# Attention of eight heads in one stage, with transposed values, interleaved projections and denominators carried by DMA

## The edit

The two attention stages of a layer become one over eight heads. V of all heads is projected first (tiles of 512 columns), together with K and Q of heads 0 and 1; K and Q of each next pair of heads are projected in pieces of three, three and two matmuls between the key tiles. The square of the QK norm moves from ScalarE to GpSimd, on a copy that VectorE takes out of the bank. K is no longer padded: scores contract over 64 rows. Cached keys are done 1024 queries at a time. In the values product V is the stationary operand and the probabilities move, so the result is already transposed and the denominators lie in one row; they are gathered by DMA onto 128 partitions, inverted, written to DRAM and read back onto 64 partitions. The ring of probabilities has 4 places where it had 8, the bias table one buffer loaded in three parts where it had two. The sixteen slabs go to set places (`MOD_SLOTS`).

```diff
+    BUFS = ("Y6", "Y7", "K1", "K2")
+    VTILES = (3, 3, 3, 3, 3, 1, 0, 0)
+    MOD_SLOTS = (("Y6", -1, 5), ("Y7", -1, 6), ("Y6", 0, 1), ("Y7", 0, 2), ("Y6", 0, 4), ("Y7", 0, 6), ("Y7", 1, 1),
+                 ("K1", 1, 3), ("Y7", 1, 4), ("K1", 1, 6), ("Y7", 1, 7), ("K1", 2, 1), ("K2", 2, 3), ("K1", 2, 5),
+                 ("K2", 2, 6), ("K1", 2, 7))
-    def attn_phase(l, hh):
+    def attn_phase(l):
...
+        def group_at(p, off):
+            q = p - 2 - off
+            c, n = divmod(q, 40)
+            return (c + 1, n // 4) if 0 <= c < 3 and n % 4 == 0 and n < 32 else None
...
+            def piece(h, j, b):
+                r0, r1 = WINDOWS[j]
+                a, z = max(r0, 8 * b), min(r1, 8 * b + 8)
+                return pe.matmul(OUT[b % 2][0:mrows(h), (a - 8 * b) * 64:(z - 8 * b) * 64],
+                                 lhsT=vcols(Vaug[:, j, h // 2, :], h),
+                                 rhs=PT[:, (h * 16 + j) % NP, (a - r0) * 64:(z - r0) * 64], start=False,
+                                 stop=(j == LASTJ[b]))
...
+            for n in range(8):
+                for _ in range(VTILES[n]):
+                    vtile(i)
+                    i += 1
+                if n >= 1:
+                    ssum(n - 1)
+                    slab(-1, n, n - 1)
+                item(n, 0, 8)
+            ssum(7)
+            scores(0)
+            for p in range(NPOS + 2):
+                if p + 1 < NPOS:
+                    scores(p + 1)
+                if p >= 2 and T[p - 2][0] == "w":
+                    values(T[p - 2][1], T[p - 2][2])
+                g = group_at(p, 0)
+                if g:
+                    slab(g[0] - 1, g[1], g[0] * 8 + g[1] - 2 if g[1] >= 1 else g[0] * 8 - 1)
+                for st, (k0, k1) in enumerate(((0, 3), (3, 6), (6, 8))):
+                    g = group_at(p, st)
+                    if g:
+                        item(g[0] * 8 + g[1], k0, k1)
+                g = group_at(p, 6)
+                if g:
+                    ssum(g[0] * 8 + g[1])
...
+            for p in range(NPOS + 14):
+                if p < NPOS and T[p][0] == "w":
+                    bias_mul(T[p][1], T[p][2])
+                if p - 1 in DONE:
+                    unload(*DONE[p - 1])
...
+                g = group_at(p, 2)
+                if g:
+                    take(g[0] * 8 + g[1])
+                if p - 5 in DONE:
+                    h, b = DONE[p - 5]
+                    invert(h * 4 + b)
+                g = group_at(p, 7)
+                if g:
+                    nrm(g[0] * 8 + g[1])
+                if p - 13 in DONE:
+                    h, b = DONE[p - 13]
+                    finish(h * 4 + b)
...
+            for c in range(1, 4):
+                for n in range(8):
+                    square(c * 8 + n)
+                    slab_loads(c - 1, n)
+                    if n % 2:
+                        scale(c * 8 + n - 1)
...
+            def gather(m):
...
+                sp_dma(den[m % 4][:, :], yu[m % 4][row:row + 1, :].rearrange("o (p i) -> o p i", i=4), f"den{m % 2}", l, m)
+            def spread(m):
+                sp.wait_ge(*at("rden", l, m))
+                sp_dma(rdram[l, m].rearrange("(p i) -> p i", i=4), rden[m % 4][:, :], "rdst", l, m)
+            def fetch(m):
...
+                sp_dma(rb[m % 2][rowsof(h), :], rdram[l, m].partition_broadcast(64), f"rb{m % 2}", l, m)
```

More of the change, by code:

```diff
@@ L232, in prefetch @@
         elif kind == "attn":
[L233 to L236, removed]
+            pool.dma_start(out=wv[:, :, :], in_=rows(w_in[l], 0, D, 2048, 2560)).then_inc(*dsig("wnext", "attn", l))
+            for part in range(2):
+                c0 = 1024 + (1 - part) * 512
+                pool.dma_start(out=wkq0[:, :, part * 128:(part + 1) * 128],
+                               in_=rows(w_in[l], 0, D, c0, c0 + 128)).then_inc(*dsig("wkq0", l, 0))
         elif kind == "hyena":
@@ L1168, in dve_attn @@
-        def dve_attn():
-            for i in (14, 15):
-                dve.wait_ge(*at(f"vout{i % 2}", *K, i))
-            dve.wait_ge(*at("vaug", *K, 15))
-            dve.wait_ge(*at("qkn", *K, 15))
-            dve.wait_ge(*at("kcT", *K))
-            dve.memset(PT[:, :, 0:64], 0.0)
-            def bias_mul(s):
-                hl, j = divmod(s, 16)
+            rstd(7)
+            for p in range(NPOS):
+                kind, h, x = T[p]
+                act.wait_ge(*at("score", l, p))
+                if kind == "c":
+                    if x >= 2:
+                        act.wait_ge(*at("cpv", l, h, 1))
+                    elif h >= 1:
+                        act.wait_ge(*at("cpv", l, h - 1, 3))
+                    act.activation(out=PTc[:, x % 2, :], in_=PAIR[p % 2][:, :], func=AF.Exp,
+                                   scale=0.125).then_inc(*sig("prob", l, p))
+                else:
+                    s = h * 16 + x
+                    w = (WINDOWS[x][1] - WINDOWS[x][0]) * 64
+                    if s >= NP:
+                        act.wait_ge(*at("pv", l, s - NP))
+                    act.activation(out=PT[:, s % NP, 0:w], in_=PAIR[p % 2][:, 0:w], func=AF.Exp,
+                                   scale=0.125).then_inc(*sig("prob", l, p))
+                g = group_at(p, 6)
+                if g:
+                    rstd(g[0] * 8 + g[1])
@@ new lines, in dve_attn, with take, nrm, slab_out @@
+        def dve_attn():
+            def take(q):
+                dve.wait_ge(*at("qkmm", l, q))
+                if q >= 3:
+                    if (q - 3) % 2 == 0:
+                        dve.wait_ge(*at(f"kout{q % 3}", l, q - 3))
+                        dve.wait_ge(*at("ktz", l, (q - 3) // 2))
+                    else:
+                        dve.wait_ge(*at("qkn", l, q - 3))
+                dve.tensor_copy(out=raw[q % 3][:, :], in_=MM).then_inc(*sig("evict", l, "qk", q))
+            def nrm(q):
+                c, n = divmod(q, 8)
+                dve.wait_ge(*at("qkrs", l, q))
+                if n % 2:
+                    if q in (17, 25):
+                        dve.wait_ge(*at("slab", l, max(8 + x for x, s in enumerate(MOD_SLOTS) if s[0] == ("Y6", "Y7")[c - 2])))
+                    dve.tensor_tensor(out=yT[:, 4 + c, blk(n // 2)], in0=raw[q % 3][:, :], in1=rs[q % 2][:, :],
+                                      op=ALU.mult).then_inc(*sig("qkn", l, q))
+                else:
+                    dve.scalar_tensor_tensor(out=raw[q % 3][:, :], in0=raw[q % 3][:, :], scalar=gk, in1=rs[q % 2][:, :],
+                                             op0=ALU.mult, op1=ALU.mult).then_inc(*sig("qkn", l, q))
+            def slab_out(ph, g):
+                sl = SLAB_AT.get((ph, g))
+                if sl is not None:
+                    dve.wait_ge(*at("slab", l, sl))
+                    dve.tensor_tensor(out=modv[:, l, 2 * sl:2 * sl + 2], in0=SS[:, 0:2],
+                                      in1=sm(l * PL + C_BMOD + 2 * sl, 2), op=ALU.add).then_inc(*sig("evict", l, "slab", sl))
+            def va(i):
+                dve.wait_ge(*at("vf", l, i))
+                o, v = Vaug[:, i, :, :], vf[i % 2][:, :].rearrange("p (c h f) -> p c h f", c=4, h=2)
+                dve.tensor_copy(out=o[:, :, 0:64], in_=v[:, :, 0, :])
+                dve.tensor_copy(out=o[:, :, 96:160], in_=v[:, :, 1, :]).then_inc(*sig("vaug", l, i))
+            def bias_mul(h, j):
@@ L1205, in out @@
-            def out(n):
-                c, g = divmod(n, 4)
-                dve.wait_ge(*at("ytr", *K, n))
-                dve.tensor_copy(out=yT[:, ysl + c, blk(g)], in_=psT[:, 0:512]).then_inc(*sig("yat", *K, n))
-            for s in range(68):
-                if s < 64:
-                    bias_mul(s)
-                if s >= 3:
-                    hl, j = divmod(s - 3, 16)
-                    if 15 in done_at[j] and s - 3 < 64:
-                        norm(hl, 3)
-                    elif s - 3 < 64:
-                        for i in done_at[j]:
-                            if i % 4 == 3:
-                                norm(hl, i // 4)
-                if 37 <= s < 53 and (s - 37) % 4 == 0:
-                    out((s - 37) // 4)
@@ L1238, in attn_phase @@
-        dve_proj()
-        pool_proj()
-        sp_proj()
-        pool.wait_ge(*at("vmm", *K, 15))
-        pool.wait_ge(*at("qkmm", *K, 15))
-        if hh == 0:
-            prefetch("attn", l, 1)
-        else:
-            prefetch("hyena", l)
-        for sl in range(sl0, sl0 + len(steps)):
-            load_slab(slabs, l, sl, sl0)
+                if j in (0, 4, 12):
+                    dve.wait_ge(*at(f"ebt{(0, 4, 12).index(j)}", l, h))
+                dve.wait_ge(*at("prob", l, pos[("w", h, j)]))
@@ new lines, in bias_mul, with unload @@
+                s = h * 16 + j
+                o = PT[:, s % NP, 0:(r1 - r0) * 64]
+                dve.tensor_tensor(out=o, in0=o, in1=ebt[:, a0:a0 + r1 - r0, :].rearrange("p a k -> p (a k)"),
+                                  op=ALU.mult).then_inc(*sig("biased", l, s))
```

(169 more changed lines are left out.)

457 lines of the change are left out of this document (168 added, 289 removed).

## The computation

```python
q = rms_norm(u_q.reshape(B, L, NA_HEADS, NA_HEAD_DIM), q_norm_g)     # 8 heads of 64
k = rms_norm(u_k.reshape(B, L, NA_HEADS, NA_HEAD_DIM), k_norm_g)
v = u_v.reshape(B, L, NA_HEADS, NA_HEAD_DIM)
# latent queries: one softmax over their 8 x 16 neighbourhood and all 256 cached keys
s_nb = jnp.einsum('brchd,brikhd->bhrcik', qg, kg) * scale + bias[None]
s_ctx = jnp.einsum('brchd,bkhd->bhrck', qg, k_ctx) * scale
p = jax.nn.softmax(jnp.concatenate([s_nb, s_ctx], axis=-1), axis=-1)
o = einsum(p_nb, vg) + einsum(p_ctx, v_ctx)
```

## Baseline

| | |
|---|---|
| median of 3 runs | 2478.88 us (2474.47 to 2717.62) |
| profiled execution, its own time | 2477.89 us |
| its span, slowest core | 2476.3 us (cores 2450.3 to 2476.3) |
| granted clock, cores | 0.916 to 0.923 |
| busy: PE, DVE, ACT, POOL | 84%, 42%, 38%, 31% |
| chain that ended last: PE, DMA, DVE, ACT | 62%, 11%, 8%, 7% |
| `slab<-w_mod` on that chain | 6% of the span |

### Profiler output for the unedited kernel

The page is one execution under the profiler, slowest core; times in us unless marked ns, Lnnn a source line. Parts: engine busy times, 40 slices in busy tenths (PEclk is TensorE's granted clock), DMA queues, the critical chain, the costliest instruction groups (busy, mean ns, idle before and its releaser), DMA issues.

```text
span 2476.3 us, 37979 instructions; the slowest of 8 cores (2450.3 to 2476.3 us)
## 1 busy us (share of the span) xinstructions
PE 2085.7 (84%) x12464; PEld 1046.4 (42%) x12464; DVE 1040.6 (42%) x1670; ACT 938.9 (38%) x1528; POOL 773.5 (31%) x762
## 2 busy tenths in 40 slices
PE   4587978696857888999999786787777789999999
PEld 1132354454434533444444363544345334444444
DVE  4534653444556943203031523534587451221303
ACT  3244367667611036232313546676501162112120
POOL 1023537051024613251514044240065304233240
PEclk7598989798879999999999888988899899999999
DMA  9678454927174560745240048554374502222213
GB/s 197 139 221 245 129 115 118 135 83 124 26 185 134 166 94 7 142 84 139 51 99 1 1 100 137 100 118 78 81 234 143 104 1 35 35 39 40 43 17 136
DMA packets 207891, 252.39 MB, mean 102 GB/s; under 512 B 11158, under 2 KB 160951, under 8 KB 206263
## 3 DMA queue, kind: packets, MB, share of 16 engines
q0 software_dynamic: 105056, 75.32, 22.4%
q1 hardware_dynamic: 98040, 143.20, 18.5%
q10 hardware_dynamic: 4608, 31.46, 3.9%
HBM read 267.58 MB, written 57.67 MB: 131 GB/s over the span
## 4 chain that ended last, share of the span: by engine, by line
PE 62%; DMA 11%; DVE 8%; issue 7%; ACT 7%; POOL 2%; POOLq 1%; SPq 1%; ACTq 0%; DVEq 0%
PE ps L1720 17%; PE ps L1705 17%; DMA slab<-w_mod 6%; PE ps L925 4%; PE ps L1692 4%; PE ps L1329 4%; PE ps L480 3%; PE ps L940 2%; PE ps L1446 1%; DMA oddt<-oddt 1%; PE ps L805 1%; POOLq L225 1%; ACT hT L350 1%; DMA ebx<-biasbank 1%; PE ps L1084 1%
## 5 line engine op out<-in xcount | busy, mean ns | idle before, releaser
L1780 DVE SCALAR_TENSOR_TENSOR xT<-ps,modv,xT 128x512 f32<-128x512 f32 x256 | 192.2, 751 | 662.4 <-PE ps L1720 662.4
L1705 PE MATMUL ps<-hT,wr 128*128 128x512 bf16 x2048 | 449.1, 382 | 17.4 <-ACT rl L1748 17.4
L1720 PE MATMUL ps<-yT,wr 128*128 128x512 bf16 x2048 | 444.1, 379 | 0.0
L1817 POOL TENSOR_TENSOR yT<-rl 128x512 bf16<-128x512 bf16 x256 | 265.2, 1038 | 321.9 <-ACT rl L1748 321.7
L1748 ACT ACTIVATE rl<-ps 128x512 bf16<-128x512 f32 x256 | 152.4, 597 | 489.7 <-PE ps L1705 478.8
L1705 PEld LDWEIGHTS ps<-hT,wr 128*128 128x128 bf16 x2048 | 200.9, 98 | 262.8 <-issue 25.7
L1720 PEld LDWEIGHTS ps<-yT,wr 128*128 128x128 bf16 x2048 | 200.1, 98 | 240.7
L1165 ACT ACTIVATE PT<-ps 128x576 bf16<-128x576 f32 (+7 forms) x256 | 156.3, 637 | 44.2 <-PE ps L1084 41.3
L1185 DVE TENSOR_TENSOR PT<-PT,ebt 128x576 bf16<-128x576 bf16 (+7 forms) x256 | 112.7, 449 | 142.6 <-ACT PT L1165 140.0
L925 PE MATMUL ps<-hT,wnext 128*128 128x512 bf16 x512 | 126.8, 392 | 7.0 <-POOLq L225 2.7
L1692 PE MATMUL ps<-yT,wo 128*128 128x512 bf16 x512 | 117.1, 391 | 17.3 <-POOLq L225 17.3
(11 more groups left out here) (181 smaller groups left out, 3063.9 us busy)
## 6 DMA issues: line engine op xcount, KB each, us to landing
slab<-w_mod POOLq DMA_DIRECT2D x40, 512.0 KB, 12.5
fr<-fwdE SPq DMA_DIRECT2D x64, 256.0 KB, 4.4
kb<-khat SPq DMA_DIRECT2D x64, 256.0 KB, 3.7
fr<-invE SPq DMA_DIRECT2D x64, 256.0 KB, 3.8
wr<-w_up POOLq DMA_DIRECT2D x16, 1024.0 KB, 10.5
wr<-w_down POOLq DMA_DIRECT2D x16, 1024.0 KB, 8.7
ebx<-biasbank ACTq DMA_DIRECT2D x16, 960.0 KB, 9.4
etab<-ebx ACTq DMA_DIRECT2D x16, 960.0 KB, 7.0
```

Of the source, the lines that this page charges most:

```text
L1705: m = pe.matmul(BANK[n % 4], lhsT=ring[r % 4][:, k, (fc % 4) * 128:(fc % 4 + 1) * 128], rhs=hT[:, k, blk(b)], start=(k == 0), stop=(k == 7))
L1720: m = pe.matmul(BANK[n % 4], lhsT=ring[r % 4][:, fc, (dc % 4) * 128:(dc % 4 + 1) * 128], rhs=actT[:, fc, blk(b)], start=(fc == 0), stop=(f ...
L1780: dve.scalar_tensor_tensor(out=xT[:, dc, blk(b)], in0=BANK[n % 4], scalar=modv[:, l, 40 + dc:41 + dc], in1=xT[:, dc, blk(b)], op0=ALU.mult ...
L1817: pool.tensor_tensor(out=actT[:, fc, blk(b)], in0=rl[n % 2][:, :], in1=rl[n % 2][:, :], op=ALU.mult).then_inc(*sig("sqr", l, fg, n))
```

## On the chip

New time over old: 1.0965, so slower.

The kernel became slower: 2720.99 us median (2702.88 to 2792.99, 4 runs; 2714.84 without the slowest) against 2476.89 us for the kernel before on the same chip, a ratio of 1.0965 with a 95% interval of 1.0884 to 1.1045. The forecast was 2447 us.

A forecast was written before the change was run, and what follows sets the result against it. Three nearly balanced engines going in order were to bound attention: start 52, loop 188 and end 10 us make 250 against 266 us a layer, 32 us saved in all, giving 2447 us, range 2385 to 2525.

The forecast's parts named there:

- the term of the loop: Attention loop of a layer: 160 places in 188 us, with TensorE needing about 190 us of a layer at full clock.
- The term for the end: End of each attention stage: the last denominators' three DMAs in a row and the barrier, 10 us.
- The way to the other side: Loop: denominators' DMAs queue behind slabs, stopping TensorE 1.5 us a block; kernel 2540 us; slower by over 2%: 0.16.
- Slab waits: Attention: 17 us loop starts and part of later slab waits go; reloads some four places before use leave five or six stalls.
- ScalarE and VectorE: Attention, per layer: ScalarE loses the squares, from 178 to about 155 us; VectorE rises from 116 to about 160 us.
- The start: Start of each attention stage, projecting V and the first pair of heads: 52 us.

## Review

### Why the prediction was wrong

The forecast was 2447 us, from 250 us for an attention stage against 266 us before. A stage took 388 us on the slowest core, and the kernel 2721 us, a ratio of 1.0965 (1.0884 to 1.1045).

**The cause.** Two things that the change brought made the stage slower, and together they are about 167 of some 239 us over the kernel before (2480 us on the chips of the runs named here, where the ratio puts the changed kernel at 2719 us, 2699 to 2739). One is the way of the denominators: gather by DMA, reciprocal, store to DRAM, read back. With all of it left out the changed kernel took 2631 us, 88 us less. The other is that the scores contract over 64 rows of the array where they had 128, half of them zeros. On the kernel before, this alone cost 83 us (2563 us, ratio 1.0333, 1.0313 to 1.0353) and put the granted clock of its attention loops from about 0.81 to 0.50. With the chain left out and all matmuls of the loop on the whole array, rows and columns, the changed kernel took 2552 us, another 79 us less; how much of these is the rows and how much the columns of the values product was not parted in that kernel.

**The step that failed** was the term of the loop: 160 places in 188 us, built on "that engine needs about 190 us of a layer at full clock". The loop took 300 us. TensorE was busy for 292 us of a stage at a mean clock of 0.72; in the last 87 us of the loop, where no projections ran between the scores, the clock was 0.56. The amount of work was near enough: with the chain out and the whole array in use TensorE was busy for 218 us of a stage, at clocks of 0.83 to 0.96, which is an estimated 200 us at full clock. What failed was the clock. Of the stretches before only the projections, on 128 rows, came near the full one (0.96), and the loops had 0.82 and 0.80. The diff said that K is no longer padded, and the forecast gave that no price at all. The Trainium skill, "TensorE: Matmul & The Clock Gate", section "What's actually happening", names the same two levels, 1.2 and 2.4 GHz, and has the gate follow how busy TensorE has been. The two levels agree with these traces; busy time in the trace alone doesn't explain them, since a loop 86% busy on 64 rows ran at 1.2 GHz throughout and one 66% busy on 128 rows ran at 0.96 of 2.4 GHz.

**The term for the end** was mis-sized too: three DMAs in a row and the barrier were put at 10 us. TensorE stood idle for 18.3 and 18.5 us at the end of the two stages, for three stores of reciprocals one after another and a last read back; without the chain it was 3.9 us in each. That is 29 of the chain's 88 us.

**The way to the other side** was named: the denominators' DMAs queue, VectorE waits in order, 1.5 us at each of the 64 blocks of the kernel, 2540 us. The size came close, for 88 us over 64 blocks is 1.4 us, but partly by luck: 29 of them are not paid by the block but at the two ends. The mechanism was right for a part. What the trace shows is not slab traffic first but the sync queue's own wait: it stood for 107 us of a stage until stores had landed, before it issued the read back, and could not issue the next gather. With the reciprocal, the store, the read back and the multiply placed two to five places later that wait fell to 9 us and the kernel took 2671 us; with the same DMAs and no waits between them it took 2673 us. The other half, about 42 us over the run without the DMAs, stays when nothing waits inside the chain: 19 us of it at the two ends, 8 us as longer waits for slabs (seven of the sixteen 512 KB slabs landed in 10.6 us and not 6.8), and 15 us that were not traced. The chance of 0.16 for all that is slower by over 2% was far too small: the changed kernel leaves two places between a store and its read back, 2.4 us at the forecast's 1.2 us a place, and the store took 4.8 us to land.

**Slab waits** were to go in part, with five or six short stalls left. They went for the larger part: TensorE waited once, 5.9 us, for a slab in layer 0's attention where it had waited 24.9 us. The gain was there, and hidden.

**ScalarE and VectorE** were put at about 155 and 160 us of a stage and had 159 and 152. They were near, and neither engine was over half busy in the changed kernel's loop.

**The start** was put at 52 us and took 70. It streams as many columns as one projection stretch before, which took 54, K tail included. The chain of waits shows where the rest is, in the last items, which have one V tile (the sixth) or none (the seventh and eighth) beside them:

```profile
424.43 3.45 PE ps L978 x8
...
429.01 1.04 POOL sq L1266
...
431.14 0.70 ACT rs L1112
...
432.80 3.45 PE ps L978 x8
```

Product, copy, square on GpSimd, column sum, logarithm, slab and the next product follow one another, 8.4 us from the sixth item's product to the seventh's and 6.5 us to the eighth's, which has no slab. The product itself takes 3.45 us, twice its time at full clock (1.73 us in the same stage), after TensorE has stood idle. There were also waits for stores of V of 256 KB through a ring of two, 7.7 us once. This was read from the trace and not tried by a run.

**What stays open** is the last 72 us over the kernel before, with the chain out and the whole array in use. The start has some 67 us of a stage there, where 52 had been forecast. The loop takes 230 us, at a clock of 0.93 to 0.96 with no engine over 73% busy, where 188 had been forecast. Whether the cause is the order of the pieces of the projections between the scores, the two score buffers, or the ring of four probability places was not tried. Nor is the sum exact: the whole array with the chain kept took 2669 to 2749 us, so the two main costs overlap, and how much each has depends on which is mended first. The chain's share is also that of the slowest core: by the median of the eight cores, leaving it out gained 62 us.

### What to carry to other kernels

Before taking zero rows out of a matmul's operands to save memory, look at the granted clock: the streamed columns stay the same and the clock may fall to 1.2 GHz, so price every such matmul at both levels. A small DMA in a loop is priced by its latency and by what its queue holds up meanwhile: leave as many places between issue and use as the landing takes (4 to 5 us here, at 1.4 to 1.9 us a place), put no wait for a landing in a queue that has other work to issue, and price the last one before a barrier in full, as nothing covers it. When two costs overlap, as here, mend both in one experiment before judging either.

### What the runs showed of the hardware

- Scores on 64 rows held the clock at 0.50 through whole loops, with TensorE 86 to 88% busy; the same matmuls with 64 more rows of zeros ran at 0.82 and 0.80, 68 to 70% busy. With rows and columns full the changed loop ran at 0.93 to 0.96. The 128-row projections between such scores slowed too: a mean of 481 ns for 512 columns against 389 ns before, and 426 ns with the whole array in use and the small DMAs out.
- A DMA of 2 KB in pieces of 16 bytes, issued by SyncE, landed in 4.8 us (to DRAM, median) and 4.0 us (within SBUF), up to 13.1 and 13.8 us at worst, where a store of 256 KB landed in 2.2 us in the same stage. With nothing passed from one to the next the medians were 4.2 and 2.4 us. The Trainium skill, "DMA: Bandwidth & Descriptors", section "Anatomy of one DMA — SWDGE (gpsimd) path", puts the fixed cost of a DMA issued from GpSimd at about 2 us, most of it the receipt of the write, and heaviest for DRAM. These DMAs were issued from another engine; that DRAM is the slower agrees, and the latencies measured here are 1.2 to 2.4 times that figure.
- With 64 DMAs of 2 KB and 32 of 128 KB added to a stage, transfers of 288 to 512 KB landed 1.1 to 1.9 times as late (a slab in 10.6 us and not 6.8, a part of the bias table of 320 KB in 6.4 us and not 3.4, one of 288 KB in 4.4 us and not 4.0), and stores of K of 256 KB in 3.4 us as before.
